# Rows 8 on loaded behind u's weights, slabs behind the rows, and two orders changed, in an eight-core encoder block

## The chip, the cores and the metric

The kernel runs on the 8 cores of one Trainium2 chip. Each core computes one batch element of 2048 tokens by 1024 channels on its own; no data passes between cores. The time is device microseconds of the slowest core. Engines are named as in the profile: PE is TensorE's matmuls and PEld its weight loads, DVE is VectorE, ACT ScalarE, POOL GpSimd (which also issues the weights' DMAs) and SP SyncE (which issues the rows' DMAs).

## The reference, cut to what matters

```python
mod = silu(c) @ ada_w + ada_b
sh_m, sc_m, gt_m, sh_f, sc_f, gt_f = split(mod, 6)
h = rmsnorm(x, mix_pre_g) * (1 + sc_m) + sh_m
u_pool, q, k, v, g_ret, gate_logits = split(h @ w_in, cuts)
y_pool = pool_branch(u_pool, pool_w, pool_scale) @ w_branch_pool     # windows 2, 4, 8, 16
y_ret = (silu(g_ret) * groupnorm(retention(rope(q), rope(k), v))) @ w_branch_ret
gates = sigmoid(gate_logits + b_branch_gate)
y = (gates[0] * y_pool + gates[1] * y_ret) @ w_out
x = x + gt_m * rmsnorm(y, mix_post_g)
h = rmsnorm(x, ffn_pre_g) * (1 + sc_f) + sh_f
x = x + gt_f * rmsnorm(square(relu(h @ w_ff1)) @ w_ff2, ffn_post_g)
```

## The kernel before

The 2048 tokens are 16 tiles of 128 rows, in 4 blocks of 512. Every engine has its own hand-written program, and semaphores tie them; an engine executes its program strictly in order, so what stands ahead in it is waited for.

**Front.** SP loads rows of x (tile t into `xr[t % 8]`, L297). ACT squares and sums them (L905; from tile 8 on each square stands behind the copy of one of u's sums, L921), POOL makes the root (`power`, L388 and L392), DVE scales the row to bf16 (`xn_scale`, L1100), PE turns it (`x_turn`, L574), and DVE multiplies by 1 + sc_m's column into `hT` (`h_scale`, L1143). `x_turn(t)` waits for the scaled tile t and for hT of tile t - 2. The sums of u, 16 of them (4 blocks of 4 columns, 8 matmuls of 128x512 each, L587), have one `x_turn` behind each of the first ten. The pooling (`pool_block`, L1190 to L1174) is three tree sums per block on DVE.

**Slabs.** A slab of weights is 8 x 512 columns in bf16 (1.05 MB), converted by the DMA from f32. POOL issues all of them into one queue: ada_w's columns 2 and 3 (the scale sc_m), u's, g's, ada 0 and ada 1 (the shift sh_m), q's, k's, v's, then six more of ada_w through three places (`ADAW`), the branch and gate weights.

**g and the shift.** g's 16 sums (L599) are made from an hT without the shift. Products with ada 0 and 1 (L568) give the shift `sm`; its product with g's weights (L629) gives the bias `gb`, copied on DVE (L1221), with which ACT evicts every sum of g by Silu (L928). After g has read a block, DVE adds the shift into hT (`shift`, L1206).

**Loop over tiles.** For i = 0 to 18: PE makes q, k and v of tile i (L637), turns q and k of tile i - 1, makes its scores (L657), its outputs (L669, L671) and its part of the state (L678), and turns the normed output of tile i - 3 (`back`). DVE does rope (L1236, L1239), the mask (L1249), the state (L1256 to L1268), norm statistics (L1278, L1282) and the product with silu(g) (`gate_out`, L1292). POOL adds the ropes' halves (L435) and makes the norms' roots (L449). ACT copies the turned q and k (`qkT`, L941), the state, v and the norm (L949). In eight iterations (`ADA_AT`) a further product with ada_w is made, and in eight (`FOLD_AT`) the pool weights are folded into w_branch_pool.

**Gates.** 64 half units (`half_unit(m)`) follow: 8 matmuls for a gate and 4 for its branch, each in a pair of PSUM banks (`PAIR`, `BANKS`). The first four are mixed into the loop's end; ACT makes the sigmoid (L973), DVE multiplies (`unit`) and merges. Then come w_out, the residual through HBM, and the MLP.

Of the kernel before, what the change touches and what calls it, by code (L numbers as in the profile page):

```python
# [17 lines left out]
NT = 16  # L18
# [65 lines left out]
def build():  # L84
# [24 lines left out]
    with es:  # L109
# [124 lines left out]
        FOLD_AT = {2 + n: n for n in range(8)}  # L234
# [5 lines left out]
        PAIR = [0, 1, 0, 1, 2, 0] + [(m - 5) % 3 for m in range(6, 64)]  # L240
# [48 lines left out]
        def sp_program(eng):  # L289
            q = Queue(eng)  # L290
            eng.dma_start(out=cc[:], in_=cc_d).then_inc(sem["cc_l"], 16)
            for t in range(NT):
                if t == 6:
                    q.wait_ge(sem["l_a1"], 16)
                if t >= 8:
                    q.wait_ge(sem["dve_xnb"], t - 7)
                eng.dma_start(out=xr[t % 8][:], in_=x_d[t * 128:(t + 1) * 128, :]).then_inc(sem[f"xl{t % 8}"], 16)  # L297
                if t == 0:
                    eng.dma_start(out=cf[:], in_=cf_d).then_inc(sem["cf_l"], 16)
                    eng.dma_start(out=cb[:], in_=cb_d).then_inc(sem["cb_l"], 16)  # L300
                    eng.dma_start(out=pos_i[:], in_=pos_d).then_inc(sem["pos_l"], 16)
# [76 lines left out]
        def pool_program(eng):  # L378
# [18 lines left out]
            eng.dma_start(out=w_g[:], in_=slab(win_d, 2048)).then_inc(sem["l_g"], 16)  # L397
            ada_load(0)
            q.wait_ge(sem["cf_l"], 16)
            for t in range(NT):  # L400
                q.wait_ge(sem["act_sq"], t + 1)
                power(ssq[:, t:t + 1], sme[:, t:t + 1], srs[:, t:t + 1], "pool_rs")
                if t == 3:
                    ada_load(1)
                elif t == 6:
                    eng.dma_start(out=w_q[:], in_=slab(win_d, 512)).then_inc(sem["l_q"], 16)
                elif t == 9:
                    eng.dma_start(out=w_k[:], in_=slab(win_d, 1024)).then_inc(sem["l_k"], 16)
                elif t == 12:
                    eng.dma_start(out=w_v[:], in_=slab(win_d, 1536)).then_inc(sem["l_v"], 16)  # L410
# [42 lines left out]
            for i in range(NT + 2):  # L453
# [30 lines left out]
                if i == 11:  # L484
                    q.wait_ge(sem["pe_fold"], 8)
                    eng.dma_start(out=wbr_s[:].rearrange("p (c a) n -> p c (a n)", a=2),
                                  in_=wbr_d.rearrange("(c p) n -> p c n", p=128)).then_inc(sem["l_wbr"], 16)
# [70 lines left out]
        def pe_program(eng):  # L558
# [137 lines left out]
            def half_unit(m):  # L696
# [4 lines left out]
                if before is not None:  # L701
                    q.wait_ge(sem["dve_e"], before + 1)
                elif PAIR[m] == 0:
                    q.wait_ge(sem["dve_rk"], NT)
                    q.wait_ge(sem["act_v"], NT)
                elif PAIR[m] == 1:
                    q.wait_ge(sem["act_fold"], 8)
                    q.wait_ge(sem["act_qk"], NT)
                else:
                    q.wait_ge(sem["dve_R"], NT - 1)  # L710
                    q.wait_ge(sem["dve_ro"], NT)
                    q.wait_ge(sem["dve_mod"], 12)
# [7 lines left out]
                ins.then_inc(sem["pe_gate"], 1)  # L720
                if g == 0:
                    q.wait_ge(sem["act_fold"], 8)
                    q.wait_ge(sem["dve_pl"], 4)
                else:
                    q.wait_ge(sem["l_wbr"], 16)
                    q.wait_ge(sem["dve_ro"], b * 4 + 4)
# [7 lines left out]
            for i in range(NT + 3):  # L734
                if i < NT:
                    if i == 0:
                        q.wait_ge(sem["act_g"], 8)
                    q.wait_ge(sem["dve_sh"], i // 4 + 1)
                    if i >= 3:
                        q.wait_ge(sem["dve_ro"], i - 3)  # L740
                    if i - 1 in ADA_AT:
                        q.wait_ge(sem["dve_mod"], ADA.index(ADA_AT[i - 1]) + 1)
                    if i:
                        q.wait_ge(sem["dve_rq"], i)
                    proj(w_q, i, 0).then_inc(sem["pe_q"], 1)
                if 1 <= i <= NT:
                    turn_qk(i - 1)
                if i == NT:
                    half_unit(0)
# [11 lines left out]
                if 3 <= i:  # L761
                    if i < NT:
                        q.wait_ge(sem["dve_rq"], i + 1)
                    back(i - 3)
# [15 lines left out]
            half_unit(3)  # L780
            q.wait_ge(sem["dve_fin"], 7)
# [114 lines left out]
        def act_program(eng):  # L896
# [96 lines left out]
            gate_esc(2)  # L993
# [85 lines left out]
        def dve_program(eng):  # L1079
# [41 lines left out]

            table(0, targ, 0.0)
            xn_scale(0)
# [54 lines left out]
            def pool_block(b):  # L1178
# [15 lines left out]
                tr[0] += 1  # L1194
                q.wait_ge(sem["dve_tree"], tr[0])
# [14 lines left out]
            pool_block(0)  # L1210
# [8 lines left out]
            pool_block(1)  # L1219
# [3 lines left out]
            pool_block(2)  # L1223
            shift(0)
            pool_block(3)
# [87 lines left out]
            for i in range(NT + 3):  # L1313
# [8 lines left out]
                if i >= 3:  # L1322
# [29 lines left out]
            unit(3)  # L1352
            merge(1)
# [142 lines left out]
```

## Time and profile before

| | us |
|---|---|
| median of 3 runs | 964.99 (964.12 to 965.55) |
| the profiled execution | 968.28 |
| its span on the slowest core (core 0) | 966.7 |
| spans of the other cores | 955.4 to 964.1 |
| PE busy | 872.9 (90%) |
| DVE busy | 437.7 (45%) |
| ACT busy | 304.6 (32%) |
| POOL busy | 160.3 (17%) |

The span runs from the first to the last instruction of a core. The rows further down give times in us from its start. A line of the timeline holds merged instructions: their start, their length, the engine, the line of the kernel, out<-in and their number; in square brackets stands the engine's idle time before them and what ended it.

### The profile page before, as it was taken

How to read it: one execution, taken by the hardware profiler on the slowest of the kernel's cores; microseconds unless marked ns; L12 is line 12 of the kernel's file. 1: busy time of each engine (PE TensorE's matmuls, PEld its weight loads, DVE VectorE, ACT ScalarE, POOL GpSimd, SP SyncE). 2: the span in 40 equal slices, each digit the busy share in tenths (PEclk: the TensorE clock that was granted, in tenths of full speed). 3: DMA queues.
4: the chain of work that ended last, by engine and by line, in shares of the span. 5: the costliest groups of instructions: out<-in, count | busy, mean ns of one | idle time of the engine just before them, and what ended most of it. 6: DMA issues, size and time to landing. Idle time of an engine off the chain costs nothing.

```text
span 966.7 us, 13790 instructions; the slowest of 8 cores (955.4 to 966.7 us)
## 1 busy us (share of the span) xinstructions
PE 872.9 (90%) x4834; PEld 417.9 (43%) x4834; DVE 437.7 (45%) x782; ACT 304.6 (32%) x574; POOL 160.3 (17%) x302
## 2 busy tenths in 40 slices
PE   1468898999899999899999996999999999999996
PEld 1234445565444444344444442444444444444442
DVE  4546887777533442546544313344133432244122
ACT  3242225655522331433333203233122322133100
POOL 4121036666500010110211001000000000000000
PEclk9999899999999999899999997999999999999998
DMA  9999666949495239452299933200131001310021
GB/s 205 218 213 140 79 85 77 139 56 129 48 184 75 76 89 193 141 111 87 63 194 211 199 75 121 97 1 13 75 109 66 0 23 66 109 44 1 1 88 66
DMA packets 52596, 95.92 MB, mean 99 GB/s; under 512 B 2720, under 2 KB 34736, under 8 KB 52528
## 3 DMA queue, kind: packets, MB, share of 16 engines
q0 software_dynamic: 37664, 43.13, 33.2%
q1 hardware_dynamic: 14864, 51.91, 15.9%
q8 instruction: 40, 0.66, 0.3%
q14 instruction: 28, 0.23, 0.1%
HBM read 121.36 MB, written 16.79 MB: 143 GB/s over the span
## 4 chain that ended last, share of the span: by engine, by line
PE 75%; DMA 8%; DVE 8%; issue 3%; ACT 2%; POOL 2%; DVEq 0%; POOLq 0%; ACTq 0%; SPq 0%
PE ps L834 23%; PE ps L870 17%; PE ps L718 10%; PE ps L637 6%; PE ps L793 5%; PE ps L729 5%; DMA adaP<-ada_w 3%; PE ps L854 3%; PE ps L587 2%; PE ps L574 2%; DMA stE<-x1d 1%; DMA x1d<-xs 1%; DMA xs<-x1d 1%; DVE hT L1206 1%; DMA xr<-x 1%
## 5 line engine op out<-in xcount | busy, mean ns | idle before, releaser
L870 PE MATMUL ps<-w,hidden 128*128 128x512 bf16 x896 | 196.6, 381 | 6.7 <-DVE hidden L1411 5.4
L834 PE MATMUL ps<-h2T,w 128*128 128x512 bf16 x768 | 166.2, 379 | 0.0
L870 PEld LDWEIGHTS ps<-w,hidden 128*128 128x128 bf16 x896 | 87.5, 98 | 112.5 <-issue 10.2
L1411 DVE TENSOR_TENSOR hidden<-relu 128x512 bf16<-128x512 f32 x128 | 87.8, 691 | 104.7 <-ACT relu L1057 104.5
L1057 ACT ACTIVATE relu<-ps 128x512 f32<-128x512 f32 x128 | 76.4, 597 | 140.7 <-PE ps L834 126.9
L834 PEld LDWEIGHTS ps<-h2T,w 128*128 128x128 bf16 x768 | 75.1, 98 | 90.6 <-issue 0.5
L388 POOL TENSOR_SCALAR stat<-stat 128x1 f32<-128x1 f32 x48 | 10.2, 213 | 590.0 <-ACT junk L999 381.0
L999 ACT ACTIVATE junk<-ps 128x1024 bf16<-128x1024 f32 x32 | 32.7, 1022 | 195.4 <-PE ps L870 124.8
L1370 DVE SCALAR_TENSOR_TENSOR tmp<-ps,stat,coef_f 128x1024 f32<-128x1024 f32 x16 | 20.5, 1284 | 138.4 <-POOL stat L392 138.4
L973 ACT ACTIVATE esc<-ps,cc 128x512 f32<-128x512 f32 x64 | 43.7, 687 | 91.7 <-PE ps L718 91.7
L718 PE MATMUL ps<-hT,gate_sg 128*128 128x512 bf16 x256 | 62.3, 387 | 4.2 <-DVE esc L1298 4.2
L1298 DVE TENSOR_TENSOR esc<-esc,ps 128x512 f32<-128x512 f32 x64 | 42.9, 685 | 48.0 <-PE ps L729 47.2
L718 PE MATMUL ps<-hT,gate 128*128 128x512 bf16 x256 | 61.2, 382 | 1.1 <-DVE esc L1298 1.1
L793 PE MATMUL ps<-wo,mergedT 128*128 128x512 bf16 x256 | 57.9, 379 | 0.0
L834 PE MATMUL ps<-h2T_early,w 128*128 128x512 bf16 x256 | 56.2, 379 | 0.1
L1370 DVE SCALAR_TENSOR_TENSOR tmp<-ps,stat,coef_m 128x1024 f32<-128x1024 f32 x16 | 20.5, 1283 | 66.1 <-POOL stat L392 66.1
L574 PE MATMUL ps<-cb,xnb 128*128 128x128 bf16 x128 | 12.3, 256 | 40.4 <-DVE hT L1143 20.8
L1374 DVE TENSOR_TENSOR xs<-xs,tmp 128x1024 f32<-128x1024 f32 x32 | 39.2, 1225 | 5.5 <-DVE tmp L1370 5.5
L718 PEld LDWEIGHTS ps<-hT,gate_sg 128*128 128x128 bf16 x256 | 25.4, 100 | 35.4 <-issue 7.0
L834 PEld LDWEIGHTS ps<-h2T_early,w 128*128 128x128 bf16 x256 | 25.0, 98 | 30.5 <-issue 1.2
L793 PEld LDWEIGHTS ps<-wo,mergedT 128*128 128x128 bf16 x256 | 25.1, 98 | 30.2
L718 PEld LDWEIGHTS ps<-hT,gate 128*128 128x128 bf16 x256 | 24.9, 98 | 30.3 <-issue 1.7
(169 smaller groups left out, 1046.8 us busy)
## 6 DMA issues: line engine op xcount, KB each, us to landing
w<-w_ff POOLq DMA_DIRECT2D x16, 1024.0 KB, 29.6
xs<-x1d SPq DMA_DIRECT2D x28, 512.0 KB, 4.1
xr<-x SPq DMA_DIRECT2D x16, 512.0 KB, 15.5
xs<-x SPq DMA_DIRECT2D x16, 512.0 KB, 4.5
x1d<-xs SPq DMA_DIRECT2D x16, 512.0 KB, 5.4
out<-xs SPq DMA_DIRECT2D x16, 512.0 KB, 2.9
adaP<-ada_w POOLq DMA_DIRECT2D x4, 1024.0 KB, 38.6
w_u<-ada_w POOLq DMA_DIRECT2D x3, 1024.0 KB, 12.0
```

The lines of the kernel that those rows point to most:

```text
L637: ins = eng.matmul(ps[:, bank, :], lhsT=hT[:, t // 4, k, (t % 4) * 128:(t % 4 + 1) * 128], rhs=w_[:, k, :], start=k == 0, stop=k == 7)
L718: ins = eng.matmul(ps[:, gb, :], lhsT=gates_w[g][a_][:, k, off:off + 128], rhs=hT[:, b, k, :], start=k == 0, stop=k == 7)
L729: ins = eng.matmul(ps[:, rb, :], lhsT=w_[:, j * 2 + a_, off:off + 128], rhs=src[:, b, j, :], start=j == 0, stop=j == 3)
L793: ins = eng.matmul(ps[:, yb + half, :], lhsT=mergedT[:, b % 2, c, tl * 128:(tl + 1) * 128], rhs=wo_slab[half][:, c, :], start=c == 0, stop ...
L834: ins = eng.matmul(ps[:, 4 + f % 2, :], lhsT=w1[s_][:, k, fo:fo + 128], rhs=h_t[:, k, :], start=k == 0, stop=k == 7)
L870: ins = eng.matmul(ps[:, yb + half, :], lhsT=hidden[:, f, tl * 128:(tl + 1) * 128], rhs=w2[s_][:, f % 4, half * 512:(half + 1) * 512], sta ...
L973: eng.activation(out=esc[m % 4][:], in_=ps[:, BANKS[PAIR[m]][0], :], func=AF.Sigmoid, bias=cc[:, CC_BG + g * 8 + dc:CC_BG + g * 8 + dc + 1 ...
L1057: eng.activation(out=relu_sc[min(b, 1)][f % 2][:], in_=ps[:, 4 + f % 2, :], func=AF.Relu).then_inc(sem["act_relu"], 1)
L1298: eng.tensor_tensor(out=esc[m % 4][:], in0=esc[m % 4][:], in1=ps[:, BANKS[PAIR[m]][1], :], op=ALU.mult).then_inc(sem["dve_e"], 1)
L1370: eng.scalar_tensor_tensor(out=tmp[:], in0=ps2(bank), scalar=stat[:, c0 + 2:c0 + 3], in1=coef[:], op0=ALU.mult, op1=ALU.mult).then_inc(sem ...
L1374: eng.tensor_tensor(out=xs[n % 2][:], in0=xs[n % 2][:], in1=tmp[:], op=ALU.add).then_inc(sem["dve_y"], 1)
L1411: eng.tensor_tensor(out=hidden[:, f, :], in0=relu_sc[min(b, 1)][f % 2][:], in1=relu_sc[min(b, 1)][f % 2][:], op=ALU.mult).then_inc(sem["dv ...
```

## The change

Seven things change. (1) SP's load of row 8, and so of all behind it, waits for u's weights (`l_u`). (2) POOL issues g's slab behind the power of row 9, ada 0 behind that of row 11, ada 1 behind row 13, and q's, k's and v's behind row 15. (3) DVE scales row 0 ahead of the first table, and puts h_scale(t + 1) ahead of the scaling of row t + 4. (4) The pooling of a block is cut in two (`pool_start`, `pool_rest`), and g's bias is copied between the halves of block 1. (5) `shift(3)` moves from iteration 1 to 5, the pool weights' scaling from 1 to 2, and the eight folds and the load of the retention branch's weights two iterations on. (6) At the loop's end half unit 0 stands ahead of the turn of tile 15, half unit 3 ahead of the last `back`, and the sigmoid of half unit 2 ahead of the last norm; `gate_out(15)` stands behind unit 3. (7) Half units 4 and 5 use bank pairs 0 and 1 instead of 2 and 0, and the waits of half units 0 and 1 for act_v and act_qk stand behind the gate's matmuls.

```diff
-        FOLD_AT = {2 + n: n for n in range(8)}
+        FOLD_AT = {4 + n: n for n in range(8)}
...
-        PAIR = [0, 1, 0, 1, 2, 0] + [(m - 5) % 3 for m in range(6, 64)]
+        PAIR = [0, 1, 0, 1, 0, 1] + [(m - 4) % 3 for m in range(6, 64)]
...
                 if t >= 8:
+                    q.wait_ge(sem["l_u"], 16)
                     q.wait_ge(sem["dve_xnb"], t - 7)
...
-            eng.dma_start(out=w_g[:], in_=slab(win_d, 2048)).then_inc(sem["l_g"], 16)
-            ada_load(0)
...
-                if t == 3:
+                if t == 9:
+                    eng.dma_start(out=w_g[:], in_=slab(win_d, 2048)).then_inc(sem["l_g"], 16)
+                elif t == 11:
+                    ada_load(0)
+                elif t == 13:
                     ada_load(1)
-                elif t == 6:
...
-                if i == 11:
+                if i == 13:
                     q.wait_ge(sem["pe_fold"], 8)
...
                 elif PAIR[m] == 0:
                     q.wait_ge(sem["dve_rk"], NT)
-                    q.wait_ge(sem["act_v"], NT)
                 elif PAIR[m] == 1:
                     q.wait_ge(sem["act_fold"], 8)
-                    q.wait_ge(sem["act_qk"], NT)
...
                 ins.then_inc(sem["pe_gate"], 1)
+                if m == 0:
+                    q.wait_ge(sem["act_v"], NT)
+                elif m == 1:
+                    q.wait_ge(sem["act_qk"], NT)
...
+                if i == NT + 1:
+                    gate_esc(2)
                 if i >= 2:
                     norm(i - 2)
...
+            xn_scale(0)
             table(0, targ, 0.0)
-            xn_scale(0)
...
-                if t + 4 < NT:
-                    xn_scale(t + 4)
+                if 1 <= t and t + 3 < NT:
+                    xn_scale(t + 3)
...
-            pool_block(1)
+            pool_start(1)
             q.wait_ge(sem["pe_gb"], 1)
...
-            pool_block(2)
+            pool_rest(1)
+            pool_start(2)
+            pool_rest(2)
             shift(0)
...
-                if i == 1:
+                if i == 5:
                     shift(3)
+                if i == 2:
                     q.wait_ge(sem["l_pw"], 16)
...
             unit(2)
             unit(3)
+            gate_out(NT - 1)
             merge(1)
```

DVE in the front, before, from hT of tile 2 on (xnb_89 from xr_85 is the scaling of row 6, xnb_90 of row 7, xnb_87 of row 8):

```order
L1143 TENSOR_TENSOR hT<-ps,am 128x8x128 [waits pe_hT]
L1100 TENSOR_SCALAR xnb_89<-xr_85,srs 128x1024 [waits pool_rs,xl6]
L1143 TENSOR_TENSOR hT<-ps,am 128x8x128 [waits pe_hT]
L1100 TENSOR_SCALAR xnb_90<-xr_86,srs 128x1024 [waits pool_rs,xl7]
L1143 TENSOR_TENSOR hT<-ps,am 128x8x128 [waits pe_hT]
L1100 TENSOR_SCALAR xnb_87<-xr_79,srs 128x1024 [waits pool_rs,xl0]
L1143 TENSOR_TENSOR hT<-ps,am 128x8x128 [waits pe_hT]
```

The same place now, from hT of tile 3 on:

```order
L1147 TENSOR_TENSOR hT<-ps,am 128x8x128 [waits pe_hT]
L1104 TENSOR_SCALAR xnb_89<-xr_85,srs 128x1024 [waits pool_rs,xl6]
L1147 TENSOR_TENSOR hT<-ps,am 128x8x128 [waits pe_hT]
L1104 TENSOR_SCALAR xnb_90<-xr_86,srs 128x1024 [waits pool_rs,xl7]
L1147 TENSOR_TENSOR hT<-ps,am 128x8x128 [waits pe_hT]
L1104 TENSOR_SCALAR xnb_87<-xr_79,srs 128x1024 [waits pool_rs,xl0]
L1147 TENSOR_TENSOR hT<-ps,am 128x8x128 [waits pe_hT]
```

The rows read alike, but the product that stands ahead of row 6's scaling was tile 2's and is now tile 3's; ahead of row 8's it was tile 4's and is now tile 5's.

DVE between the shift and the pooling of block 2, before:

```order
L1190 TENSOR_TENSOR pooledT<-ua 128x512 [waits act_u]
L1192 TENSOR_TENSOR treeA<-ua 128x1578
L1159 TENSOR_TENSOR treeB<-treeA 128x3x524 [waits dve_tree]
L1174 SCALAR_TENSOR_TENSOR pooledT<-treeB,ua 128x512 [waits dve_tree]
L1159 TENSOR_TENSOR treeA<-treeB 128x2x520
L1174 SCALAR_TENSOR_TENSOR pooledT<-treeA,ua 128x512 [waits dve_tree]
L1159 TENSOR_TENSOR treeB<-treeA 128x512
L1174 SCALAR_TENSOR_TENSOR pooledT<-treeB,ua 128x512 [waits dve_tree]
L1221 COPY gb<-ps 128x4 [waits pe_gb]
```

and now:

```order
L1194 TENSOR_TENSOR pooledT<-ua 128x512 [waits act_u]
L1196 TENSOR_TENSOR treeA<-ua 128x1578
L1228 COPY gb<-ps 128x4 [waits pe_gb]
L1163 TENSOR_TENSOR treeB<-treeA 128x3x524 [waits dve_tree]
L1178 SCALAR_TENSOR_TENSOR pooledT<-treeB,ua 128x512 [waits dve_tree]
```

The bias's copy moved ahead of six operations of block 1.

PE at the loop's end, behind the outputs of tile 15, before (onb_106 and onb_107 are the normed tiles 14 and 15; gate_0 with wbp_s is half unit 2, gate_1 with wbr_s half unit 3):

```order
L574 MATMUL ps<-cb,onb_106 128x128 [waits dve_ro]
L574 MATMUL ps<-cb,onb_106 128x128 x3
L718 MATMUL ps<-hT,gate_0_149 128x512 [waits dve_e]
L718 MATMUL ps<-hT,gate_0_149 128x512 x7
L729 MATMUL ps<-pooledT,wbp_s 128x512 x4
L574 MATMUL ps<-cb,onb_107 128x128 [waits act_on,dve_ro]
L574 MATMUL ps<-cb,onb_107 128x128 x3
L718 MATMUL ps<-hT,gate_1_150 128x512 [waits dve_e]
L718 MATMUL ps<-hT,gate_1_150 128x512 x7
L729 MATMUL ps<-retoutT,wbr_s 128x512 x4
```

and now:

```order
L574 MATMUL ps<-cb,onb_106 128x128 [waits dve_ro]
L574 MATMUL ps<-cb,onb_106 128x128 x3
L716 MATMUL ps<-hT,gate_0_149 128x512 [waits dve_e]
L716 MATMUL ps<-hT,gate_0_149 128x512 x7
L731 MATMUL ps<-pooledT,wbp_s 128x512 x4
L716 MATMUL ps<-hT,gate_1_150 128x512 [waits dve_e]
L716 MATMUL ps<-hT,gate_1_150 128x512 x7
L731 MATMUL ps<-retoutT,wbr_s 128x512 x4
L574 MATMUL ps<-cb,onb_107 128x128 [waits act_on,dve_ro]
L574 MATMUL ps<-cb,onb_107 128x128 x3
```

The last turn, which waits for the norm of tile 15, stands behind half unit 3.

## Rows read from the trace of the kernel before

**Rows 1.** The waits of the first 92 us: us in total, times, longest.

```profile
PE ps L574 <- DVE hT L1143: 20.8, 10, 5.5
```

**Rows 2.** Timeline of TensorE: start, us, operation xcount [idle before <- what ended it].

```profile
36.17 1.01 PE L574 MATMUL ps<-cb,xnb 128*128 128x128 bf16 x8 [0.78 <-DVE hT L1143]
...
43.49 3.56 PE L587 MATMUL ps<-hT,w_u 128*128 128x512 bf16 x8
46.88 0.61 PE L574 MATMUL ps<-cb,xnb 128*128 128x128 bf16 x8
...
52.03 0.61 PE L574 MATMUL ps<-cb,xnb 128*128 128x128 bf16 x8 [2.81 <-DVE hT L1143]
```

**Rows 3.** Timeline of all engines between two of these waits, same columns.

```profile
47.64 1.05 ACT L905 ACTIVATE junk<-xr 128x1024 bf16<-128x1024 f32 x1
...
50.00 0.75 DVE L1100 TENSOR_SCALAR xnb<-xr,srs 128x1024 bf16<-128x1024 f32 x1 [5.08 <-POOL srs L392]
50.66 1.22 DVE L1143 TENSOR_TENSOR hT<-ps,am 128x1024 bf16<-128x1024 bf16 x1
```

**Rows 4.** Timeline of all engines ahead of u's first sum: row 6's square.

```profile
38.29 1.06 ACT L905 ACTIVATE junk<-xr 128x1024 bf16<-128x1024 f32 x1 [8.84 <-DMA xr<-x]
```

**Rows 5.** DMA issues of the first 140 us: name, count, KB, us to landing.

```profile
xr<-x SPq DMA_DIRECT2D x16, 512.0 KB, 15.5
...
w_u<-w_in POOLq DMA_DIRECT2D x1, 1024.0 KB, 36.1
w_g<-w_in POOLq DMA_DIRECT2D x1, 1024.0 KB, 53.2
...
adaB<-ada_w POOLq DMA_DIRECT2D x1, 1024.0 KB, 11.3
```

**Rows 6.** DMA, 40 to 46 us, SP's queue: packets, MB, share.

```profile
q1 hardware_dynamic: 332, 1.21, 61.5%
```

**Rows 7.** Timeline of TensorE, the sums of g.

```profile
91.18 7.07 PE L599 MATMUL ps<-hT,w_g 128*128 128x512 bf16 x32
...
104.86 0.94 PE L629 MATMUL ps<-smb,w_g 128*128 128x2 bf16 x32
110.13 18.15 PE L599 MATMUL ps<-hT,w_g 128*128 128x512 bf16 x72 [4.33 <-ACT sgT L928]
```

**Rows 8.** Timeline of VectorE, from u's end to the loop's start.

```profile
99.93 0.23 DVE L1084 COPY modsb<-ps 128x4 f32<-128x4 f32 x2 [8.25 <-PE ps L568]
...
103.19 1.80 DVE L1159 TENSOR_TENSOR treeB<-treeA 128x1572 f32<-128x1572 f32 x1
...
109.05 0.16 DVE L1221 COPY gb<-ps 128x4 f32<-128x4 f32 x1
...
117.48 2.18 DVE L1206 TENSOR_SCALAR hT<-hT,sm 128x512 bf16<-128x512 bf16 x8
...
132.66 0.68 DVE L1236 TENSOR_TENSOR mq<-ps,cos_t 128x512 f32<-128x512 f32 x1
...
141.38 3.46 DVE L1206 TENSOR_SCALAR hT<-hT,sm 128x512 bf16<-128x512 bf16 x8
```

**Rows 9.** Timeline of TensorE, the two waits of the loop's iteration 2.

```profile
147.87 0.38 PE L657 MATMUL ps<-qkT 128*128 128x128 bf16 x4 [2.39 <-ACT qkT L941]
...
151.03 0.22 PE L669 MATMUL ps<-vt,sTm 128*128 128x128 bf16 x1 [1.05 <-ACT onb L949]
```

**Rows 10.** Timeline of TensorE at the loop's end.

```profile
259.08 1.89 PE L718 MATMUL ps<-hT,gate 128*128 128x512 bf16 x8 [1.13 <-DVE esc L1298]
...
264.06 0.38 PE L574 MATMUL ps<-cb,onb 128*128 128x128 bf16 x4 [2.23 <-ACT onb L949]
...
268.77 1.89 PE L718 MATMUL ps<-hT,gate 128*128 128x512 bf16 x8
```

**Rows 11.** DMA from 64 to 90 us: GpSimd's queue, same columns.

```profile
q0 software_dynamic: 4032, 4.07, 115.0%
```

**Rows 12.** Timeline of VectorE within one iteration: the wait ahead of the mask.

```profile
180.00 0.69 DVE L1249 TENSOR_TENSOR sTm<-ps,mask_t 128x512 bf16<-128x512 f32 x1 [1.04 <-PE ps L657]
```

More of the change, by code:

```diff
@@ L402, in pool_program @@
                 power(ssq[:, t:t + 1], sme[:, t:t + 1], srs[:, t:t + 1], "pool_rs")
-                if t == 3:
-                    ada_load(1)
-                elif t == 6:
[L406 to L410, printed above, removed]
+                if t == 9:
[3 more added lines that the diff above has]
+                elif t == 13:
+                    ada_load(1)
+            eng.dma_start(out=w_q[:], in_=slab(win_d, 512)).then_inc(sem["l_q"], 16)
+            eng.dma_start(out=w_k[:], in_=slab(win_d, 1024)).then_inc(sem["l_k"], 16)
+            eng.dma_start(out=w_v[:], in_=slab(win_d, 1536)).then_inc(sem["l_v"], 16)
             q.wait_ge(sem["pe_hT"], NT)
@@ L745, in pe_program @@
                     proj(w_q, i, 0).then_inc(sem["pe_q"], 1)
+                if i == NT:
+                    half_unit(0)
                 if 1 <= i <= NT:
                     turn_qk(i - 1)
-                if i == NT:
-                    half_unit(0)
                 if i < NT:
@@ L760, in pe_program @@
                     half_unit(1)
-                if 3 <= i:
+                if 3 <= i < NT + 2:
                     if i < NT:
@@ L780, in pe_program @@
             half_unit(3)
+            back(NT - 1)
             q.wait_ge(sem["dve_fin"], 7)
@@ L992, in act_program @@
                     gate_esc(1)
-            gate_esc(2)
             gate_esc(3)
@@ L1176, in pl_final, with pool_start @@
                                                 op0=ALU.mult, op1=ALU.subtract)
-            def pool_block(b):
+            def pool_start(b):
                 c = b * 512
@@ L1194, in pool_block, with pool_rest @@
                 tr[0] += 1
+            def pool_rest(b):
                 q.wait_ge(sem["dve_tree"], tr[0])
@@ L1208, in shift @@
                 ins.then_inc(sem["dve_sh"], 1)
-            pool_block(0)
+            pool_start(0)
+            pool_rest(0)
             q.wait_ge(sem["pe_ada"], 4)
@@ L1222, in dve_program @@
                             ).then_inc(sem["dve_gb"], 1)
-            pool_block(2)
+            pool_rest(1)
+            pool_start(2)
+            pool_rest(2)
             shift(0)
-            pool_block(3)
+            pool_start(3)
+            pool_rest(3)
             shift(1)
@@ L1311, in merge @@
                                   op=ALU.add).then_inc(sem["dve_mg"], 1)
-            for i in range(NT + 3):
+            for i in range(NT + 2):
                 if 2 <= i <= NT:
@@ L1321, in dve_program @@
                     mask_mul(i - 1)
-                if i >= 3:
+                if 3 <= i < NT + 2:
                     gate_out(i - 3)
```

## The prediction

> **What bounds the kernel now.** I read the waits of the first 92 us, then TensorE's timeline of that stretch, then the other engines' rows between two of its waits, then the same for the two ends of the loop over tiles. In nearly every later stage TensorE runs without a gap; the time that this change can touch lies in three places.
>
> First, the sums of u. TensorE waited ten times, 20.8 us in all, for VectorE's hT [rows 1]. u's first sum starts at 43.49 and takes 3.4 us at the lower of the two clock levels; from the next turn (46.88) to the one after (52.03) lie 5.15 us, of which 2.81 are a wait [rows 2]. In between, ScalarE squares row 8 (47.64), GpSimd takes the power, VectorE scales row 8 (50.00) and only then writes hT of tile 5 (50.66) [rows 3]. So tile 5's product, ready long before, stands in the queue behind row 8, which waits for u's sum 0. A turn needs 0.45 us and a sum 1.73 (32 matmuls in 6.9 us [rows 7]); two sums pass per round of 5.15 + 0.45 + 1.73 = 7.33 us. u ends at 91.2 [rows 7].
>
> Second, from u's end to the loop VectorE is the engine with no slack: it waits 8.25 us for the shift's slabs, does block 1 (100.69 to 109.05), copies g's bias only then though its sum ended at 105.8, and is busy from 109.12 to 132.66, when rope 0 starts [rows 7, 8]. g's sums end at 128.3, so they don't set that moment.
>
> Third, stalls in the loop: 2.39 + 1.05 us in iteration 2, behind shift(3) (3.46 us) and the pool weights on VectorE [rows 8, 9]; and 1.13 and 2.23 us at its end, after which a half unit and the next turns take until 268.77 instead of 266.9, at the lower clock [rows 10].
>
> **Start of u.** hT of tile 3 now stands ahead of row 6 on VectorE. Row 6 landed at 38.3 [rows 4] and, with square, power and scaling, let tile 3 through 3 us later; without it turn 5 follows turn 4, which ended at 37.2 [rows 2], and is done near 38.2. What is late next is u's weights. They landed at 39.6, 36.1 us behind their issue at 3.5 [rows 5]. Taking the slabs of g and the shift away behind them should not help, because w_g, issued 0.9 later, landed 53.2 us on, at 57.6 [rows 5], so they hadn't shared with w_u. u starts at 39.6, its first sum ends at 43.0: 3.9 us earlier than 46.9.
>
> **The middle of u.** A turn t (t from 8) now needs hT of t-2 behind row t, not row t+1. The same chain of 5.15 us is spread over three sums: 5.15 + 0.45 + 1.73 = 7.33 us per three. From 43.0, sum 9 ends 3 x 7.33 = 22.0 later, at 65.0; the last turn and six sums add 0.45 + 10.4. That is 75.9 at u's end, against 91.2.
>
> **The rows 8 on**, now issued at 39.6, must keep up. A row alone landed in 5.1 us at the least [rows 5]: row 8 at 44.4 to 44.7, where its square could start at 43.9; I add 0.1 to the sum because the chain has caught up after a few rounds, and take u's end as 76.0. Behind it a row costs 1.6 us of all 16 DMA engines and 2.6 us when slabs share them (1.21 MB in 6 us at 61.5% [rows 6]); sums want one each 2.44 us. w_g is issued after the power of row 9, near 49; by then rows 8 to 11 are in, and the four others at 2.6 us land from 52 to 60, each about when its square is due. Bounds: no late row and no chain at all gives 43.0 + 9 x 2.18 = 62.6 for sum 9, 2.4 less; rows that need row 6's 9.2 us and then 2.6 each give row 15 at 67, and u's end at 82.
>
> **Slabs.** Behind the rows, 26 us moved 4.07 MB [rows 11], 6.7 us a slab of 1.05 MB. w_g lands at about 63, ada 0 at 70, ada 1 at 76.5, w_q, w_k, w_v at 83, 90, 96.5. Wanted: w_g at 76, ada 1 at 83.8, w_q at 107. All are hidden; the nearest has 7 us. GpSimd's three issues fall between its powers and cost those at most 0.5 us each.
>
> **g and the shift.** g starts at 76.0 instead of 91.2; the bias sum ends 14.6 us later, at 90.6 (105.8 - 91.2 [rows 7]). VectorE does block 0 between 67 and 76.5, waits for ada 1's product until 84.7, does the first 2.4 us of block 1 (100.69 to 103.1 [rows 8]), waits until 90.6 and copies the bias at once. The rest of block 1 is 6.0 us and what follows is unchanged at 132.66 - 109.12 = 23.54. Rope 0 starts at 90.7 + 6.0 + 23.5 = 120.2, 12.5 us earlier. Of the 15.2 us at u's end, 2.7 are lost because VectorE now waits longer. TensorE, done with v of tile 0 near 113, then idles 8 us and comes back at the lower clock; after 4.33 us of idle 72 matmuls took 18.15 us instead of 15.5 [rows 7]. In iteration 1 half of that hides under ropes: I take 1.2 us lost, between 0 and 2.7.
>
> **The loop's start.** shift(3) goes from iteration 1 to 5, the pool weights to 2, after its rope. kv 0 is then the last thing state 0 waits for, so the 3.44 us of stalls [rows 9] go: +3.4 (bounds 2.4 and 3.4). The eight folds move two iterations on and are as many as before: nothing, and the branch weights' load still has two iterations for 11 us.
>
> **shift(3) in iteration 5.** VectorE waits some 2.6 us there per iteration, 1.0 of it ahead of the mask [rows 12] and 0.9 ahead of the next state. 3.46 us put ahead of the state push it by 2.6, ScalarE's qkT copy by 1.8 where it has about 0.5 in hand, and the norm behind it. I take -2.1 us; bounds 0 and -3.5. [rows 8] show the shift at 2.18 us when GpSimd is idle and 3.46 beside its rope adds. The Trainium skill's page SBUF — State Buffer (section SBUF: two separate sides) says VectorE and GpSimd take a shared port pair as an exclusive lock, so whichever starts first holds the other for its whole instruction. By that rule the longer shift comes back beside iteration 5's adds, as I took; without it the loss would be 0.9.
>
> **The loop's end.** Half unit 0 goes ahead of tile 15's turn and covers its wait of 1.2 us for krot, but then the scores wait about 1.1 for the qkT copy, which it used to cover: with half a turn saved, +0.3. Half unit 2 still waits for unit 0 and the table load, 1.4 us. Half unit 3 now only needs unit 1, which VectorE does right behind the statistics of tile 15, by 261.1; so it runs from 261.6, behind half unit 2, under the norm of tile 15; the last turn comes behind it and finds its data ready. Half unit 4 starts at 264.8 instead of 268.77 [rows 10]: +3.9 in all for this end, bounds 2.2 (if the clock falls there too) and 4.5.
>
> **Sum:** 12.5 - 1.2 + 3.4 - 2.1 + 3.9 = 16.5 us. The profiled execution's span is 966.7 and its time 968.28; it would come to 951.8. It lies 3.3 above the median 964.99, which becomes 948.5. Nothing after 270 us is touched: its stalls hang on loads that are issued relative to the units.
>
> **Rivals.** (a) Rows come late. They are issued one by one behind w_u and meet w_g half way, so u runs at their pace: u's end at 82, 6 us later than in the sum, 954.5. For: rows 6 and 7 took 9 us beside a slab. Against: rows 8 to 12 now have no slab beside them. (b) The loop gives back: shift(3) costs 3.5, the cold start 2.7, the end brings 2.2: 948.5 + 1.4 + 1.5 + 1.7 = 953.1. (c) u runs near TensorE's own pace and no clock falls: 944.9. (d) The orders don't matter because w_u or another slab sets the same moments again; then nothing moves, 965. (e) Slower: the slabs. Six are now issued from 49 on, and v's can't be used before 49 + 6S for S us a slab. At 6.7 that is hidden; with tile 0's v landing later than it could be used, TensorE would stand. It can be used from 111; to eat the 16.5 us on top of rope 0's 9 us of slack it must land after 136, so 49 + 6S > 136 and S > 14.5 decides. One slab alone takes 11.3 from issue to landing [rows 5]; at S = 16 it lands at 145, some 9 us beyond, 974. The Trainium skill's page SBUF — State Buffer says in the same section that GpSimd can't write its descriptors while VectorE runs a mode that takes both ports; VectorE's row scaling between 49 and 63 may be such, which would be one reason for slow slabs. The trace speaks against it: with VectorE busy all through 64 to 90, slabs passed at 6.7 us [rows 11].
>
> **Chances.** The sum as it stands, 945.5 to 952: 0.60. (a) 0.17, (b) 0.10, (c) 0.08, (d) 0.02, (e) 0.03. Range 944.5 to 956, which leaves out (d), (e) and the tails of (a) and (c). Within 0.2% (about what a measurement of this kernel can tell from no change) is 2 us: faster 0.95, same 0.02, slower 0.03.
>
> **What would show it.** u's first sum at 39.6 and three sums between waits for hT; u's end at 76; the copy of g's bias right behind its sum, near 90.7; rope 0 at 120; no wait for qkT in iteration 2 but one of about 2 us in iteration 6; half unit 3 ahead of the last turn with no wait for onb. Wrong would be: ScalarE waiting for xr in rows 8 to 15 (a), TensorE waiting for w_g, ada 1 or w_v (e), or rope 0 later than 126.

## The result and the profile after

The changed kernel takes 950.73 us (median of 4 runs, the lowest 950.23) against 964.56 for the one before on the same chip: ratio 0.9855, 95% interval 0.9836 to 0.9874, some 14.0 us or 1.45% faster. One of the four runs (969.61) had one die at a lower clock; such runs, here and in the experiments, are in the medians given (without them the changed kernel has 950.68) but not in the ratios. The forecast was 948.5 (944.5 to 956). The profiled execution took 950.78 us; I read its slowest core, 2. Ahead of u's end, the waits of the first 92 us (columns as in [rows 1]):

```profile
PE ps L574 <- DVE hT L1147: 6.0, 6, 2.4
PE ps L587 <- DMA w_u<-w_in: 1.1, 1, 1.1
```

The 20.8 us of waits for hT [rows 1] are 6.0, and TensorE now waits for u's weights instead, 1.1 us. Its timeline from the first sum of u on, to be set against [rows 2]:

```profile
40.00 3.57 PE L587 MATMUL ps<-hT,w_u 128*128 128x512 bf16 x8 [1.10 <-DMA w_u<-w_in]
43.40 1.02 PE L574 MATMUL ps<-cb,xnb 128*128 128x128 bf16 x8
44.22 2.46 PE L587 MATMUL ps<-hT,w_u 128*128 128x512 bf16 x8
...
51.75 0.61 PE L574 MATMUL ps<-cb,xnb 128*128 128x128 bf16 x8 [0.62 <-DVE hT L1147]
...
57.49 0.61 PE L574 MATMUL ps<-cb,xnb 128*128 128x128 bf16 x8 [1.01 <-DVE hT L1147]
...
64.82 0.61 PE L574 MATMUL ps<-cb,xnb 128*128 128x128 bf16 x8 [0.44 <-DVE hT L1147]
```

The first sum starts at 40.00 instead of 43.49, and the wait ahead of a turn is 0.4 to 1.0 us instead of 2.81. Next VectorE from u's end to the loop, to be set against [rows 8], and then TensorE's sums of g and what follows, against [rows 7]:

```profile
86.75 0.23 DVE L1088 COPY modsb<-ps 128x4 f32<-128x4 f32 x2 [8.07 <-PE ps L568]
...
92.73 0.16 DVE L1228 COPY gb<-ps 128x4 f32<-128x4 f32 x1 [2.83 <-PE ps L629]
...
122.23 0.68 DVE L1246 TENSOR_TENSOR mq<-ps,cos_t 128x512 f32<-128x512 f32 x1
```

```profile
77.99 7.07 PE L599 MATMUL ps<-hT,w_g 128*128 128x512 bf16 x32
...
91.68 0.94 PE L629 MATMUL ps<-smb,w_g 128*128 128x2 bf16 x32
93.81 15.70 PE L599 MATMUL ps<-hT,w_g 128*128 128x512 bf16 x72 [1.19 <-ACT sgT L931]
...
123.65 3.57 PE L637 MATMUL ps<-w_q,hT 128*128 128x512 bf16 x8 [8.93 <-DVE mq L1249]
```

VectorE waits for the bias sum, 2.83 us, where it waited for nothing before; g's sums have a break of 1.19 us instead of 4.33; TensorE, done early, waits 8.93 us ahead of q's sum of iteration 1, which then runs at the lower of the clock's two levels. The first window below is that sum, with a granted clock of 0.50 of full speed; the second is what follows, at 1.00. A line has the window, its length, busy time and count of PE, PEld, DVE, ACT and POOL, the granted clock, the DMA share and GB/s:

```profile
123.65:127.00 3.35, 3.35 (x8) 1.16 (x9) 1.05 (x2) 0.00 (x0) 2.77 (x4) 0.50 1.05 159
127.60:131.20 3.60, 3.60 (x23) 1.79 (x21) 2.39 (x5) 1.02 (x1) 1.41 (x2) 1.00 1.08 139
```

The two waits of iteration 2 [rows 9] are gone. In their place stand three in iteration 6, 1.8 us together, behind the shift of block 3 on VectorE:

```profile
161.46 3.46 DVE L1212 TENSOR_SCALAR hT<-hT,sm 128x512 bf16<-128x512 bf16 x8
```

```profile
167.34 0.38 PE L657 MATMUL ps<-qkT 128*128 128x128 bf16 x4 [1.07 <-ACT qkT L944]
168.11 0.38 PE L574 MATMUL ps<-cb,onb 128*128 128x128 bf16 x4 [0.39 <-DVE mq L1249]
...
170.56 0.22 PE L669 MATMUL ps<-vt,sTm 128*128 128x128 bf16 x1 [0.34 <-ACT onb L952]
```

At the loop's end, against [rows 10], half unit 3 (250.99) runs ahead of the last turn, which finds its data ready:

```profile
242.99 0.38 PE L657 MATMUL ps<-qkT 128*128 128x128 bf16 x4 [1.26 <-ACT qkT L944]
...
248.41 1.89 PE L716 MATMUL ps<-hT,gate 128*128 128x512 bf16 x8 [1.15 <-DVE esc L1308]
...
250.99 1.89 PE L716 MATMUL ps<-hT,gate 128*128 128x512 bf16 x8
252.72 1.03 PE L731 MATMUL ps<-retoutT,wbr_s 128*128 128x512 bf16 x4
253.58 0.39 PE L574 MATMUL ps<-cb,onb 128*128 128x128 bf16 x4
...
254.02 1.89 PE L716 MATMUL ps<-hT,gate 128*128 128x512 bf16 x8
```

To add this up I took the same moments from the timelines of all eight cores of each profiled execution and averaged them. "u start" (u's first sum), "u end" (g's first sum) and "half unit 4 at" are moments; the columns between are stretches: u's end to rope 0, rope 0 to q's sum of iteration 3, then to iterations 6, 7 and 15, and from there to half unit 4.

```
kernel            u start  u end  rope 0   q3     q6    q7    q15    hu 4   | half unit 4 at
before              43.7    90.8   41.5   19.6   23.7   7.0   59.9   26.1   | 268.4
after               39.5    76.7   44.2   16.2   23.8   9.3   60.2   22.4   | 252.8
difference          -4.2   -14.1   +2.8   -3.4   +0.1  +2.3   +0.4   -3.6   | -15.6
```

Behind half unit 4 nothing changes: 692.1 us to the end before, 691.8 after (mean over the cores). Fourteen of the 15.6 us are there when u ends: 4.2 because its first sum starts earlier, 9.9 in its sums. The loop's end gives 3.6. The moves of the bias and the shift fall in the five stretches between, which give 3.4 and take 5.5.

### The profile page after: what moved, and what is told of

Read it like the earlier page. It is cut to its first block, busy times and chain, and to the rows that moved or that the text cites. A ratio compares the mean times of both kernels' runs of the same rounds, so it can differ in the third digit from the quotient of the medians.

```text
span 949.2 us, 13792 instructions; the slowest of 8 cores (941.0 to 949.2 us)
## 1 busy us (share of the span) xinstructions
PE 869.9 (92%) x4834; PEld 416.9 (44%) x4834; DVE 438.6 (46%) x782; ACT 304.9 (32%) x574; POOL 161.4 (17%) x302
## 4 chain that ended last, share of the span: by engine, by line
PE 77%; DMA 9%; DVE 8%; issue 3%; ACT 2%; POOL 1%; DVEq 0%; SPq 0%; POOLq 0%; ACTq 0%
PE ps L837 23%; PE ps L873 19%; PE ps L716 10%; PE ps L637 5%; PE ps L796 5%; PE ps L731 5%; DMA w_u<-w_in 4%; PE ps L857 3%; PE ps L574 2%; PE ps L587 1%; DMA stE<-x1d 1%; PE ps L599 1%; DMA xr<-x 1%; DMA x1d<-xs 1%; DVE hT L1212 1%
## 5 line engine op out<-in xcount | busy, mean ns | idle before, releaser
L637 PE MATMUL ps<-w_q,hT 128*128 128x512 bf16 x128 | 31.9, 394 | 8.9 <-DVE mq L1249 8.9
```

Source lines behind the costliest of these rows:

```text
L637: ins = eng.matmul(ps[:, bank, :], lhsT=hT[:, t // 4, k, (t % 4) * 128:(t % 4 + 1) * 128], rhs=w_[:, k, :], start=k == 0, stop=k == 7)
```

## The experiments

Seven parts change at once. I took most of them apart from both sides: a part alone on the kernel before, a part undone on the changed one, and then two edits that the traces asked for. Parts 1 and 2 were put in alone only together, parts 6 and 7 were undone only together, and the moves of the folds and of the pool weights in part 5 were not tried by themselves. The chips differ (before took 964.6, 966.1, 968.2 and 967.8 us in the four groups of runs), so times are compared as ratios to before on the same chip, and terms of 1 to 3 us by the stretches above. The changed kernel itself was timed in the first group only. In the last two groups the ratios come out up to 0.004 lower than half unit 4's moment would have them, so a gap of that size between a ratio of theirs and 0.9855 shows nothing by itself. From kernel to kernel the stretches repeat to 0.1 us where nothing was edited, with two exceptions: rope 0 to q3 (up to 0.5) and the last one, q's sum of iteration 15 to half unit 4, with the old end of the loop (25.0 to 26.5).

**DVE's order alone**, on the kernel before:

```diff
+            xn_scale(0)
             table(0, targ, 0.0)
-            xn_scale(0)
...
-                if t + 4 < NT:
-                    xn_scale(t + 4)
+                if 1 <= t and t + 3 < NT:
+                    xn_scale(t + 3)
```

> The kernel before with one part of the change alone: DVE's start (row 0 scaled ahead of the first table, and rows scaled three ahead of the turns instead of four, from turn 1 on); queues, rows, bias and loop as before. My theory: the three sums per round of GpSimd, and with them most of the gain of the rows stage, come from this order, and DVE is what spaces the turns. Then the last sum of u ends 10 to 15 us earlier than before, rope 0 8 to 12 us earlier, and the time is 953 to 957. Rival, that the order of the transfers (w_u ahead of the late rows, the slabs behind them) carries it: w_u, rows and slabs still share the queues, rows 8 on come late, and no more than 4 us is gained: 961 to 965.

Measured 953.13 us, ratio 0.9867 (0.9837 to 0.9898): nearly all of the change. u starts at 39.9 and ends at 77.0, as in the changed kernel, with rows, slabs and weights issued as before.

**The transfers' order alone**, on the kernel before (rows 8 on behind u's weights, slabs behind the powers of rows 9 to 15):

```diff
                 if t >= 8:
+                    q.wait_ge(sem["l_u"], 16)
...
-            eng.dma_start(out=w_g[:], in_=slab(win_d, 2048)).then_inc(sem["l_g"], 16)
-            ada_load(0)
...
+                if t == 9:
+                    eng.dma_start(out=w_g[:], in_=slab(win_d, 2048)).then_inc(sem["l_g"], 16)
```

> The kernel before with the other half of the start alone: rows 8 on wait for u's weights, and w_g, two of the modulation slabs, w_q, w_k and w_v are issued behind the rows. DVE's order, bias and loop as before. My theory: w_u lands 3 to 4 us later than before or at the same time, nothing was held up by the slabs, and DVE's order still spaces the turns: last sum of u within 3 us of before's, time 962 to 967. Rival: the transfers carry the gain of the start, 952 to 956.

966.43 us, ratio 1.0002 (0.9984 to 1.0019). u starts at 43.3 and ends at 90.4. The wait for hT in its first 92 us (core 2) is nearly before's (19.9 us on the same core):

```profile
PE ps L574 <- DVE hT L1143: 19.4, 10, 4.4
```

**The same question from the other side**, the changed kernel without the rows' wait:

```diff
                 if t >= 8:
-                    q.wait_ge(sem["l_u"], 16)
```

> The changed kernel without one line: rows 8 on no longer wait for u's weights. What the wait did by my reading of the trace: it made row 11 late (ScalarE waited 0.92 us for it at 52.7) and left w_u alone on the queues. My theory: w_u lands within 1 us of where it does now, since only rows that have a free buffer are issued at that time, row 11 comes early, and the last sum of u ends 0 to 1.3 us earlier: ratio to the changed kernel 0.998 to 1.000. Rival, that the wait is needed: rows take the queues from w_u, the first sum starts 1 to 4 us later than 40.0, and the time is 1 to 4 us longer than the changed kernel's.

Ratio 0.9838 (0.9797 to 0.9879) from two runs, not told apart from the changed kernel's 0.9855. u starts at 39.6 (39.5 with the wait) and ends at 76.1 instead of 76.7. In the changed kernel ScalarE waits 0.92 us for row 11 (core 2):

```profile
52.74 1.06 ACT L908 ACTIVATE junk<-xr 128x1024 bf16<-128x1024 f32 x1 [0.92 <-DMA xr<-x]
```

Without the wait that row's square starts at 49.81 with no idle ahead of it. So the rows' wait protects nothing here; in the stretch it costs 0.6 us, which the times can't tell from zero.

**The loop's end undone** in the changed kernel, parts 6 and 7 as before:

```diff
-        PAIR = [0, 1, 0, 1, 0, 1] + [(m - 4) % 3 for m in range(6, 64)]
+        PAIR = [0, 1, 0, 1, 2, 0] + [(m - 5) % 3 for m in range(6, 64)]
...
-                if i == NT:
-                    half_unit(0)
                 if 1 <= i <= NT:
                     turn_qk(i - 1)
+                if i == NT:
+                    half_unit(0)
...
-            back(NT - 1)
```

> The changed kernel with the loop's end as before (the last back half in an iteration of its own, half unit 0 behind the turn, pairs of banks as before). My theory: the end's order is worth what I counted, 3.9 us, independent of the rest: from the last q sum to half unit 4 it takes 26.4 us again instead of 22.4, and the time is 954.0 to 955.0. Rival, that the wait is only moved: what half unit 4 gains, the gate units give back at the next wait for DVE's product, and the time stays within 1 us of the changed kernel's 950.7.

956.15 us, ratio 0.9898 (0.9867 to 0.9929). From the last q sum to half unit 4 it takes 26.5 us instead of 22.4 (26.1 before), and nothing is given back behind it: 692.0 us from half unit 4 to the end. Core 2 has the old wait ahead of the last turn, and a half unit at the lower clock behind it:

```profile
253.13 0.38 PE L574 MATMUL ps<-cb,onb 128*128 128x128 bf16 x4 [2.24 <-ACT onb L949]
253.35 3.50 PE L718 MATMUL ps<-hT,gate 128*128 128x512 bf16 x8
```

**The shift back in iteration 1:**

```diff
-                if i == 5:
+                if i == 1:
                     shift(3)
```

> The changed kernel with DVE's shift of block 3 back in iteration 1 (the scaling of the pooling weights stays in iteration 2). The run of DVE's order alone, which has the shift in iteration 1, takes 19.4 us from rope 0 to q's sum of iteration 3 where the changed kernel takes 16.2, and 7.0 us in iteration 6 where the changed kernel takes 9.2. My theory: the two belong to the shift, wherever it stands, so that here iteration 1 to 3 gets 2.5 to 3.3 us longer, iteration 6 2.2 to 2.3 us shorter, and the time is 951 to 952. Rival: the stalls at the loop's start were those of the cold TensorE and the late turns, not of the shift; then iteration 6 gets shorter and nothing gets longer, 948.5.

952.27 us; the ratio 0.9836 (0.9806 to 0.9867) doesn't tell it from the changed kernel, nor from the rival's 948.5 (0.983). The stretches do: rope 0 to q3 is 19.4 instead of 16.2, iteration 6 is 7.0 instead of 9.3, and q3 to q6 0.3 shorter. So the move gained 3.2 and cost 2.6. On core 2 the waits of iteration 2 stand there again:

```profile
138.64 0.38 PE L657 MATMUL ps<-qkT 128*128 128x128 bf16 x4 [1.74 <-ACT qkT L944]
...
141.81 0.22 PE L669 MATMUL ps<-vt,sTm 128*128 128x128 bf16 x1 [1.06 <-ACT onb L952]
```

**The bias copied late:**

```diff
             pool_start(1)
+            pool_rest(1)
             q.wait_ge(sem["pe_gb"], 1)
...
-            pool_rest(1)
```

> The changed kernel with g's bias copied where before has it, behind all of the pooling of block 1 instead of in its middle. The run of DVE's order alone has rope 0 at 118.5 (mean over cores), the changed kernel at 120.9, although u ends at the same time in both. My theory: DVE waits 2.8 us in the middle of block 1 for TensorE's bias sum, and DVE, not TensorE, sets rope 0; with the copy later that wait is gone, g's sums start some 3 to 4 us later into time in which TensorE waited for rope 0 anyway, and rope 0 comes 2.2 to 2.8 us earlier: 948.0 to 948.5. Rival: the later rope 0 is the work of the new order of slabs and rows; then rope 0 stays at 120.9 and the time is 950.7 or, with g's sums later, 1 to 2 us more.

950.07 us, with before at 968.2 in this group; the ratio 0.9807 (0.9779 to 0.9836) just touches the changed kernel's interval, so the gain is read from the stretches. u's end to rope 0 is 41.5 us again, 2.8 less (2.75 before rounding), and the next stretch is 0.8 shorter. TensorE waits for its bias and runs at the lower clock for a time, but has no long idle ahead of iteration 1 (core 2):

```profile
96.29 17.97 PE L599 MATMUL ps<-hT,w_g 128*128 128x512 bf16 x70 [4.70 <-ACT sgT L931]
...
119.85 1.89 PE L637 MATMUL ps<-w_q,hT 128*128 128x512 bf16 x7 [0.41 <-DVE mq L1249]
```

The early copy therefore moved a wait from TensorE, which had 9 us to spare, to VectorE, which had none: a loss of 3.5 us from u's end to q's sum of iteration 3.

**Block 1 in VectorE's wait.** VectorE, the engine that sets rope 0, waits 8.07 us ahead of the copy of the shift's slabs, and the pooling of block 1 needs only u:

```diff
             pool_start(0)
             pool_rest(0)
+            pool_start(1)
+            pool_rest(1)
             q.wait_ge(sem["pe_ada"], 4)
...
-            pool_start(1)
+            pool_start(2)
             q.wait_ge(sem["pe_gb"], 1)
...
-            pool_rest(1)
-            pool_start(2)
             pool_rest(2)
```

> The changed kernel with all of block 1's pooling done ahead of the copy of the modulation's shift, where DVE waits 8.07 us for TensorE, and the start of block 2 in front of the copy of g's bias. My theory: DVE's work up to rope 0 is one chain, and 9.4 us of it now fall into that wait; the copy of the shift comes 1.3 us later. Rope 0 comes 8 us earlier, at 113 (mean), TensorE's wait of 8.9 us ahead of q's sum of iteration 1 shrinks to 1 or less, and the 1.2 us of cold restart behind it go too: 941.5 to 943. Rival: TensorE becomes the bound, since g's sums start 1.3 to 2.5 us later and q, k and v of iteration 0 end at 116: rope 0 gains 8 but iteration 1 only 5, 945 to 946. Second rival: the work beside TensorE's sums was free and something else sets the loop's start: 950.

944.12 us, ratio 0.9746 (0.9706 to 0.9785). u's end to rope 0 is 35.9 us instead of 44.2, and q's sum of iteration 1 no longer runs at the lower clock. VectorE and TensorE on core 2:

```profile
85.90 0.23 DVE L1088 COPY modsb<-ps 128x4 f32<-128x4 f32 x2
...
91.69 0.16 DVE L1230 COPY gb<-ps 128x4 f32<-128x4 f32 x1 [2.63 <-PE ps L629]
```

```profile
111.76 1.89 PE L637 MATMUL ps<-w_v,hT 128*128 128x512 bf16 x8
114.24 1.89 PE L637 MATMUL ps<-w_q,hT 128*128 128x512 bf16 x7 [0.59 <-DVE mq L1249]
```

From u's end to half unit 4 it gains 9.2 us. The median lies above the expected 941.5 to 943, a figure for the first chip; before took 968.2 us here, and u ended 1.3 us later in this run's trace. The rival that TensorE becomes the bound is out: rope 0 comes 8.4 us and q's sum of iteration 3 9.2 us sooner behind u's end, and q's sum of iteration 1 still waits 0.59 us for VectorE.

**The shift in eight pieces**, a slice in each of iterations 3 to 10:

```diff
-                if i == 5:
-                    shift(3)
+                if 3 <= i < 11:
+                    shift(3, range(i - 3, i - 2))
```

> The changed kernel with the shift of block 3 cut into its eight slices, one in each of iterations 3 to 10, instead of all in iteration 5. My theory: 3.4 us in one piece are more than the slack between rope and the next turn, 0.43 us a time are less; iteration 6 takes 7.0 us instead of 9.2 and the others keep their 7.0: 948.3 to 948.7. Rival: DVE has no slack in these iterations, the delay of each slice reaches q's sum, and the time stays at 950.7; q's sums of iterations 3 to 11 are then 0.2 to 0.4 us further apart each.

949.82 us, ratio 0.9804 (0.9774 to 0.9835), a gap to 0.9855 that is too small to count between groups; the gain is in the stretches. Iteration 6 takes 7.0 us instead of 9.3, and the stretches behind the start of iteration 3 are otherwise unchanged. A slice costs VectorE 0.34 us, ahead of a state update for which it waits another 0.61 us (core 2):

```profile
163.41 0.34 DVE L1212 TENSOR_SCALAR hT<-hT,sm 128x512 bf16<-128x512 bf16 x1
164.37 0.69 DVE L1272 TENSOR_TENSOR Rst<-Rst,ps 128x512 f32<-128x512 f32 x1 [0.61 <-PE ps L678]
```

**DVE's order in halves.** Both on the kernel before: rows three ahead alone, then row 0 first alone.

```diff
-                if t + 4 < NT:
-                    xn_scale(t + 4)
+                if 1 <= t and t + 3 < NT:
+                    xn_scale(t + 3)
```

> The kernel before with half of DVE's change alone: rows scaled three ahead of the turns instead of four, from turn 1 on; row 0 still behind the first table. DVE's whole change brings u's end from 90.8 to 77.0 (means over the cores), 13.8 us, of which u's first sum coming at 39.9 instead of 43.7 is 3.8. My theory: the two halves add. Here the first sum stays near 43.5, the rounds of three rows get as short as in the changed kernel, u ends near 81 and the time is 955 to 959. Rival, that the first sum's start matters for everything behind it: with the late start the rows still come in pairs, u ends at 86 or later, 961 or more.

952.34 us, ratio 0.9847 (0.9830 to 0.9865): the whole gain of DVE's order, u's start at 39.8 included, and better than the 955 to 959 that I expected.

```diff
+            xn_scale(0)
             table(0, targ, 0.0)
-            xn_scale(0)
```

> The kernel before with the other half alone: row 0 scaled ahead of the first table, rows four ahead of the turns as before. My theory: the first sum of u comes at 40, 3.8 us earlier, the rounds keep before's length, u ends near 87 and the time is 960 to 964. Rival: the start is taken up by the first wait behind it and u ends where it did, 90.8: 964 to 968.

967.97 us, ratio 0.9998 (0.9984 to 1.0013): nothing, and u still starts at 43.7. My expectations split u's earlier start off to row 0, against my own prediction, which had hung it on row 6. The rows show that the prediction had it right. On core 2, with four ahead (row 0 first) and then with three ahead:

```profile
39.85 0.75 DVE L1100 TENSOR_SCALAR xnb<-xr,srs 128x1024 bf16<-128x1024 f32 x1 [3.87 <-POOL srs L392]
40.52 1.22 DVE L1143 TENSOR_TENSOR hT<-ps,am 128x1024 bf16<-128x1024 bf16 x1
...
41.88 1.01 PE L574 MATMUL ps<-cb,xnb 128*128 128x128 bf16 x8 [4.74 <-DVE hT L1143]
```

```profile
35.79 1.22 DVE L1143 TENSOR_TENSOR hT<-ps,am 128x1024 bf16<-128x1024 bf16 x1
...
39.02 3.57 PE L587 MATMUL ps<-hT,w_u 128*128 128x512 bf16 x8 [0.85 <-DMA w_u<-w_in]
...
39.91 0.75 DVE L1100 TENSOR_SCALAR xnb<-xr,srs 128x1024 bf16<-128x1024 f32 x1 [2.90 <-POOL srs L392]
```

Row 6 is scaled at 39.9 either way; the fourth hT (tile 3's) stands behind it (40.52) or ahead of it (35.79). With four ahead TensorE's turn of tile 5, and the first sum behind it, wait for that hT; with three ahead the first sum waits for u's weights instead.

**DVE's order and the loop's end, nothing else:**

> The kernel before with DVE's order and the loop's end of the change, and nothing else: rows, slabs, folds, bias and the shift of block 3 stand as before. By the stages of the runs so far (means over cores): order alone reaches half unit 4 at 253.4, its stretch from the last q sum to there is 25.0 us where the changed kernel's is 22.4. My theory: the three other parts of the change (slabs and rows, bias, shift) together gave nothing, bias +2.75, shift -3.3 and +2.3, so this kernel reaches half unit 4 at 250.8, 2 us ahead of the changed kernel: 948 to 950. Rival: the late stages hang on the other parts (folds and weights for the output that come later) and this is slower than the changed kernel's 950.7.

Its edit is the first diff of this section plus the reverse of the one under the loop's end undone. 948.50 us, ratio 0.9805 (0.9782 to 0.9829), below the changed kernel's 0.9855 with intervals apart, though the two were taken on different chips and the gap is only a little more than 0.4%. Half unit 4 comes at 250.7, as the stretches had said, where the changed kernel has 252.8, and the cores' mean spans in the profiled executions are 942.4 and 944.6. By these, parts 3, 6 and 7 without the four others are about 2 us faster than all seven.

**Both improvements together**, block 1 in VectorE's wait and the shift in eight pieces, on the changed kernel:

> The changed kernel with block 1's pooling in DVE's wait and the shift of block 3 in eight slices, the two edits that gained by themselves (half unit 4 at 245.0 and 251.2 where the changed kernel has 252.8, with u's end 1.3 and 0.4 later in those runs). My theory: from u's end to half unit 4 they gain 9.1 us and 2.3 us less what iteration 1 to 3 takes back, and they add: half unit 4 comes 11 us earlier for the same end of u, at 242, and the time is 939.5 to 942.5. Rival: DVE, now early, meets TensorE as the bound in iterations 3 to 10 and the slices cost time again: 943 to 945.

940.05 us, ratio 0.9716 (0.9699 to 0.9733); half unit 4 at 241.3, 11.5 us ahead of the changed kernel, u's end at 76.6. They add (9.2 and 2.3 us), and this is faster than both kernels: about 27 us or 2.8% below before. The stretches that the experiments rest on:

```
kernel                       u start  u end  rope 0   q3     q6    q7    q15    hu 4   | at
DVE's order alone              39.9    77.0   41.5   19.4   23.7   7.0   59.8   25.0   | 253.4
transfers alone                43.3    90.4   41.5   19.4   23.7   7.0   59.9   25.6   | 267.5
rows not behind w_u            39.6    76.1   44.2   16.2   23.8   9.3   60.2   22.4   | 252.3
loop's end undone              39.8    76.9   44.2   16.7   23.8   9.3   60.2   26.5   | 257.6
shift in iteration 1           40.6    78.0   44.2   19.4   23.5   7.0   60.2   22.4   | 254.7
bias late                      40.1    77.2   41.5   15.4   23.8   9.3   60.2   22.4   | 249.8
block 1 in the wait            40.4    78.0   35.9   15.4   23.8   9.3   60.2   22.4   | 245.0
shift in pieces                40.2    77.1   44.2   16.5   23.8   7.0   60.2   22.4   | 251.2
three ahead alone              39.8    76.6   41.5   19.4   23.7   7.0   59.8   25.0   | 252.9
row 0 first alone              43.7    90.9   41.5   19.6   23.7   7.0   59.8   25.9   | 268.3
order and end                  39.7    76.9   41.5   19.4   23.7   7.0   59.8   22.4   | 250.7
block 1 and pieces             39.7    76.6   35.9   15.4   23.8   7.0   60.2   22.4   | 241.3
```

## Why the prediction was right, and where it was off

- **Start of u.** Predicted 39.6, bound by u's weights; 39.5 on the mean, with TensorE waiting 1.1 us for the weights on core 2. Right, and the run with three rows ahead alone (39.8) shows the cause.
- **Middle of u.** Predicted 36.4 us from first sum to end, measured 37.1. The mechanism is right, three sums per round where no row is late: on core 2 the last round, from the wait at 57.49 to that at 64.82, has three sums in the predicted 7.33 us, but the one before it, from 51.75 to 57.49, has two: the turn at 57.49 waits for a product of VectorE that stands behind the late row 11. The missing 0.7 us shows there, and in the turn and the second sum at the lower clock (1.02 and 2.46 us where 0.61 and 1.89 stand once the clock is up); without the wait that makes row 11 late the mean is 36.6.
- **Rows and slabs.** Hidden, as said: w_g landed 15.9 us behind its issue at 49.5, w_v 30.6 behind 67.3, at 97.9 (predicted 96.5), and TensorE waited for neither. What I didn't say is that parts 1 and 2 could be left out; alone they gave 1.0002. Rival (a) showed its sign once, ScalarE's 0.92 us for row 11, and cost at most the 0.6 us above, not 6. Rival (e) has no support: the slab interval was about 6.6 us again, not 14.5. One reading against (e) was too strong: VectorE was not busy all through 64 to 90 but for 18.2 of these 26 us. In the changed kernel it was busy for 6.9 of the 7 us from 66 to 73 (core 2), and the DMA engines moved 172 GB/s meanwhile.
- **g and the shift.** Predicted rope 0 at 120.2; 120.9 on the mean. The copy of the bias came right behind its sum, at 92.7 on core 2 (predicted 90.7), where u ended at 78.0. The 2.7 us lost in VectorE's wait were counted, but as a cost of the earlier u; the late copy shows that they, and the sum at the lower clock, are the price of the edit itself (part 4). This step was wrong as an account, though its size was right.
- **The loop's start.** Predicted 3.4 gained and 1.2 lost, 2.2 gained in all; measured 3.4. The restart at the lower clock measures 0.8 (16.2 against 15.4 us in the kernels without the long idle), and up to 1.3 by the other kernels that have it (16.5 and 16.7). The shift out of iteration 1 is worth 3.2 by its undo and, where no sum at the lower clock stands ahead, up to 4.1 (19.4 with DVE's order alone, 15.4 with the bias late); which part the pool weights and the folds have in this I did not take apart.
- **The shift in iteration 5.** Predicted 2.1 lost, bounds 0 and 3.5; 2.3 in iteration 6 and 0.3 ahead of it by the undo. In place of one wait of about 2 us for qkT there are three, 1.07 us for qkT, 0.39 for a rope's product and 0.34 for the norm. The shift took 3.46 us again, beside the rope's adds, as the longer of the two prices in [rows 8] (by the shorter one the loss would have been 0.8, not the 0.9 in the prediction). The rule in the Trainium skill's page SBUF — State Buffer (section SBUF: two separate sides), an exclusive lock on the port pair that VectorE and GpSimd share, pointed the same way; no run here shows the lock itself apart from another cause of the longer time.
- **The loop's end.** Predicted 3.9, bounds 2.2 and 4.5; 3.6 between the means, 4.1 by its undo, 2.6 where it was added to DVE's order. The old end varies by run, the new one doesn't. The waits are the predicted ones: 1.26 for qkT, 1.15 for unit 0's product, none for onb.
- **The sum.** Predicted 16.5; the profiled executions differ by 17.5, their mean spans by 16.0, the medians by 13.8. The forecast for the profiled execution, 951.8, was 1.0 too high, that for the median 2.2 too low. The step that failed is the last one: I took off 3.3 us for the distance between the profiled execution of before and its median. That distance was no property of the kernel. Core 0 of before had 697.9 us behind half unit 4 where the mean core had 692.1, and the profiled execution of after lies at its own median. Smaller terms were mis-sized as well. By the table rope 0 gained 11.4 where 12.5 was taken, iteration 6 with its neighbours lost 2.8 where 2.1 was taken, and the loop's end gained 3.6 instead of 3.9; the loop's start, 3.4 where 2.2 was taken, made up for 1.2 of these 2.1 us. That they cancel so far is luck.

## What to carry to other kernels

Look which operation stands in front of the product that the next engine waits for; one row less of look-ahead on VectorE, which took a late row out of the way of a ready product, was worth 14 us here, and reordering the transfers around it nothing. Before an early copy is put on an engine, ask which of the two engines has slack: moving a wait from the one with 9 us to spare to the one with none costs its full length. And where the engine that sets the end waits, fill that wait with later work that is ready, and cut a long piece of side work into slices shorter than the slack of one iteration.

## What I had not expected

- Which of the cores is slowest, and by how much, changes by run: the slowest span lies 3 to 6 us above the mean of eight in these traces (6.2 before, 4.6 after, 3.2 in the kernel with both improvements). For terms of 1 to 3 us the mean of a stretch over the cores told more than the times of three rounds.
- In the late-bias kernel a wait of 4.70 us in the sums of g was followed by TensorE at the lower clock (0.50 granted from 96.3 to 100, core 2) and cost nothing in the end, since it fell ahead of a longer wait, which it used up: q's sum of iteration 1 then waited 0.41 us and ran at full clock.
